# Attention beside mLSTM: running maxima spread by DMA, two key-query banks, weights per direction one step ahead, gates beneath the projections

**Profiler page.** One profiled execution on the slowest core, in us unless ns is written; L12 is line 12 of the kernel. 1 busy time (PEld: TensorE's weight loads), 2 busy tenths in 40 slices (PEclk: granted clock), 3 DMA queues, 4 the chain that ended last, 5 costly groups with the idle time before them and its releaser, 6 DMA issues.

```text
span 2221.2 us, 25447 instructions
## 1 busy us (share of the span) xinstructions
PE 2025.3 (91%) x10581; PEld 1586.5 (71%) x10581; DVE 899.7 (41%) x1263; ACT 776.7 (35%) x1130; POOL 253.9 (11%) x327
## 2 busy tenths in 40 slices
PE   5999999988999786999999989999997897879997
PEld 2677777845886563777778758887883785659997
DVE  1423332255546535323322263333226554355544
ACT  3422222235435434222222252222224534335433
POOL 3011110021550001111110000000002360010000
PEclk7899999988998897999999989999998997589999
DMA  8355543343310023655543433332334330054653
GB/s 269 114 171 165 171 146 118 101 118 76 77 55 4 1 82 90 188 172 161 173 138 99 113 113 95 95 95 80 93 95 119 74 95 20 1 151 134 187 159 111
DMA packets 363778, 250.86 MB, mean 113 GB/s; under 512 B 30242, under 2 KB 341876, under 8 KB 363664
## 3 DMA queue, kind: packets, MB, share of 16 engines
q1 hardware_dynamic: 343024, 179.80, 29.5%
q0 software_dynamic: 20640, 69.44, 9.6%
HBM read 248.15 MB, written 1.05 MB: 112 GB/s over the span
## 4 chain that ended last, share of the span: by engine, by line
PE 80%; ACT 8%; DVE 7%; DMA 2%; issue 2%; SPq 1%; POOLq 0%; POOL 0%; DVEq 0%; ACTq 0%
PE bank L303 22%; PE bank L304 21%; PE bank L305 21%; PE bank L1392 3%; ACT tmp_b L613 2%; PE bank L1705 2%; PE bank L1423 1%; PE bank L1416 1%; ACT u_hi L617 1%; DVE w_lo L287 1%; PE bank L1639 1%; PE bank L1687 1%; DVE rstd L889 1%; PE bank L1627 1%; ACT w_hi L279 1%
## 5 line engine op out<-in xcount | busy, mean ns | idle before, releaser
L303 PE MATMUL bank<-u_hi,w_hi 128*128 128x512 f32 (+2 forms) x1872 | 698.3, 373 | 52.0 <-DVE u_lo L906 18.5
L304 PE MATMUL bank<-u_lo,w_hi 128*128 128x512 f32 (+2 forms) x1872 | 686.9, 367 | 0.0
L305 PE MATMUL bank<-u_hi,w_lo 128*128 128x512 f32 (+2 forms) x1872 | 686.1, 367 | 0.0
L287 DVE TENSOR_TENSOR w_lo<-raw,w_hi 128x2048 fp32r<-128x2048 f32 (+2 forms) x182 | 373.7, 2053 | 324.2 <-ACT w_hi L279 323.9
L303 PEld LDWEIGHTS bank<-u_hi,w_hi 128*128 128x128 f32 (+1 forms) x1872 | 359.9, 192 | 158.7 <-issue 56.7
L305 PEld LDWEIGHTS bank<-u_hi,w_lo 128*128 128x128 f32 (+1 forms) x1872 | 360.0, 192 | 58.2 <-issue 1.4
L304 PEld LDWEIGHTS bank<-u_lo,w_hi 128*128 128x128 f32 (+1 forms) x1872 | 360.7, 193 | 51.8
L279 ACT ACTIVATE w_hi<-raw 128x2048 fp32r<-128x2048 f32 (+2 forms) x182 | 311.3, 1711 | 164.0 <-PE bank L305 143.4
L434 POOL DMA_DIRECT2D ada_slot<-in_ada_w_dram x128 | 92.6, 725 | 1582.6 <-PE bank L1392 1271.5
L303 PE MATMUL bank<-ht_hi,w_hi 128*128 128x512 f32 (+1 forms) x704 | 256.8, 365 | 10.2 <-DVE ht_lo L932 8.2
L304 PE MATMUL bank<-ht_lo,w_hi 128*128 128x512 f32 (+1 forms) x704 | 256.1, 364 | 0.0
(11 more groups left out here) (235 smaller groups left out, 1658.2 us busy)
## 6 DMA issues: line engine op xcount, KB each, us to landing
ada_slot<-in_ada_w_dram POOLq DMA_DIRECT2D x128, 512.0 KB, 4.4
raw<-in_ffn_wg_dram SPq DMA_DIRECT2D x88, 512.0 KB, 4.0
raw<-in_ffn_wu_dram SPq DMA_DIRECT2D x88, 512.0 KB, 5.3
raw<-in_ffn_wd_dram SPq DMA_DIRECT2D x64, 384.0 KB, 3.6
raw<-in_ffn_wd_dram SPq DMA_DIRECT2D x64, 320.0 KB, 4.1
raw<-in_w_in_dram SPq DMA_DIRECT2D x32, 512.0 KB, 5.1
ada_first<-in_ada_w_dram SPq DMA_DIRECT2D x4, 2048.0 KB, 20.8
raw<-in_w_in_dram SPq DMA_DIRECT2D x16, 256.0 KB, 4.8
```

The lines of the kernel that those rows point to most:

```text
L287: nc.vector.tensor_tensor(w_lo[s][:, 0:size], raw[s][:, 0:size], w_hi[s][:, 0:size].bitcast(F32), ALU.subtract).then_inc(lo_ready[s], 1)
L303: nc.tensor.matmul(acc, wh, xh, start=first, stop=False)
L304: nc.tensor.matmul(acc, wh, xl, start=False, stop=False)
L305: return nc.tensor.matmul(acc, wl, xh, start=False, stop=last)
```

**Old kernel.**

| | before |
|---|---|
| median of 3 runs (lowest to highest) | 2219.59 us (2216.94 to 2227.08) |
| profiled execution's own time / its span | 2222.99 us / 2221.2 us |
| PE busy | 2025.3 us, 91% of the span |
| DVE / ACT / POOL busy | 899.7 / 776.7 / 253.9 us |
| `mixing` of layer 0, first scores to first output-projection matmul | 665.25 to 786.09 us |
| `mixing` of layer 1, the same | 1839.14 to 1950.82 us |

**Computes.**

```python
def token_mixing(u, uc, ...):
    pl = split_cols(u @ w_in + b_in); pc = split_cols(uc @ w_in + b_in)
    y_a = windowed_attention(rope(q), rope(k), v, kc, vc, sink)        # 8 heads
    y_b = silu(pl[6]) * head_layernorm(gla, gla_g)                     # gated linear attention, both directions
    qk = silu(centred_dwconv(concat([p[9], p[10]]), conv_w))           # 3 taps
    o_c = bidirectional(mlstm_chunked, (q, k * C_DH ** -0.5, v), gates)  # 4 heads, both directions
    y_c = sigmoid(pl[13]) * head_layernorm(o_c, mlstm_g)
    y = concat([y_a, y_b, y_c]) @ w_out

# mLSTM in the parallel form that the kernel uses, for one head and direction:
#   b = cumsum(log_f); a = log_i - b; g = running max of a (the row "g_max")
#   W[s, t] = exp(a[s] - g[t]) * (k[s] . q[t]) / 8   for s before t
#   hid[t] = sum_s W[s, t] v[s] / max(|sum_s W[s, t]|, exp(-(b + g)[t]))
```

**Change tried.** The row of running maxima is written to DRAM by SP once per layer and read back as a broadcast over 128 partitions into SBUF (`g_all`), one DMA per head and direction; the matmuls of `shifts` and their PSUM bank go, and the masking subtraction goes from VectorE to GpSimd. The freed bank is a second key-query bank. `weights` counts per direction, and `decays`, `keys_queries` and `weights` start one step earlier in the loop, `decays(0)` ahead of it. Of the 3-tap convolution, the keys' half goes from GpSimd to VectorE. The four Silu of queries and keys, Silu and Sigmoid of the gates, and the transposes of the gate columns run beneath the last four projection tiles. The tiles come in another order (values of mLSTM last), and the transposes of these values go to the first step of the loop.

```diff
-             COL_MK, COL_MK + P, COL_MV, COL_MV + P, COL_GG, COL_GG + P, COL_OG, COL_OG + P]
+             COL_MK, COL_MK + P, COL_GG, COL_GG + P, COL_OG, COL_OG + P, COL_MV, COL_MV + P]
+ROPE_AT = 17
...
-        S_BANK, T_BANK, PV_BANK, G_BANK, KQ_BANK, NUM_BANK = 0, 2, 4, 5, 6, 7
+        S_BANK, T_BANK, PV_BANK, KQ_BANK, NUM_BANK = 0, 2, 4, 5, 7
+        GATE_BANK, MV_BANKS = 5, (7, 4)
... SP
+                sp.wait_ge(mixer["gate_row"], 14)
+                for d in range(2):
+                    row = (2 * layer + d) * C_HEADS
+                    sp.dma_start(g_rows[row:row + C_HEADS, 0:T], g_max[32 * d:32 * d + C_HEADS, 0:T]).then_inc(g_stored, 16)
+                def spread(x):
+                    h, d = x // 2, x % 2
+                    row = (2 * layer + d) * C_HEADS + h
+                    wait(sp, mixer["w_ready"], x - 1)
+                    sp.dma_start(g_all[d][:, 0:T], g_rows[row:row + 1, 0:T].to_broadcast([P, T])).then_inc(g_loaded[d], 16)
+                sp.wait_ge(g_stored, 32 * (layer + 1))
+                sp.wait_ge(mixer["rope_step"], 9)
+                spread(0)
+                spread(1)
...
+                    if u == KT // 2 - 1:
+                        for hd in range(2, 2 * C_HEADS):
+                            spread(hd)
... GpSimd: the convolution's loop over 4 tiles becomes one over 2, and
+            def shifts(layer, T):
+                for x in range(2 * C_HEADS):
+                    d = x % 2
+                    pool.wait_ge(g_loaded[d], 16 * (C_HEADS * layer + x // 2 + 1))
+                    wait(pool, m["w_ready"], x - 1)
+                    nc.gpsimd.tensor_tensor(xg[d][:, 0:NQ, :], band[:, 1 - d, :].unsqueeze(1).to_broadcast([P, NQ, P]),
+                                            g_all[d][:, 0:T].rearrange("p (a b) -> p a b", b=P), ALU.subtract).then_inc(m["xg_ready"], 1)
... ACT
+                elif t == ROPE_AT:
+                    act.wait_ge(m["conv"], 6)
+                    act.wait_ge(m["conv_k"], 6)
+                    (four Silu of qk_conv, Silu of the two GG tiles)
+                elif t == ROPE_AT + 2:
+                    (Sigmoid of the two OG tiles, then a_col and em_col from GATE_BANK)
-                elif t == N_PROJ - 1:
-                    act.wait_ge(m["conv"], 12)
-                    (four Silu of qk_conv)
...
-                    h, step = i // per_head, i % per_head
-                    if step == 0:
+                    h, step = (i + 1) // per_head, (i + 1) % per_head
+                    if step == 0 and h < C_HEADS:
                         decays(2 * h)
...
-                nc.scalar.activation(proj[:, T_GG:T_GG + 2, 0:T], proj[:, T_GG:T_GG + 2, 0:T], ACT.Silu).then_inc(m["qk_ready"], 1)
-                nc.scalar.activation(proj[:, T_OG:T_OG + 2, 0:T], proj[:, T_OG:T_OG + 2, 0:T], ACT.Sigmoid).then_inc(m["qk_ready"], 1)
... DVE
-                def shifted(x):
-                    ... (reads bank[G_BANK], writes xg)
-                def weights(h, grp):
+                def weights(h, grp, d):
...
+                    dve.wait_ge(m["kq_done"], n + 1)
+                    dve.wait_ge(m["w_ready"], 2 * h + d + 1)
+                    src = bank[KQ_BANK + n % 2][:].rearrange("p (s t) -> p s t", s=2)
...
+            def keys_convolution(layer, m):          # at tile ROPE_AT - 1
+                for n, tap in enumerate((1, 0, 2)):
+                    for j in range(2, 4):
+                        (tap 1: tensor_scalar; taps 0 and 2: one scalar_tensor_tensor each)
... PE
-                def shifts(x):
-                    nc.tensor.matmul(bank[G_BANK][:], ident[0:64, row:row + 1].to_broadcast([64, P]), g_max[:], start=True, stop=True)
                 def keys_queries(h, grp):
...
-                    wait(pe, m["p_ready"], n_groups * h + grp)
+                    if n >= 2:
+                        pe.wait_ge(m["p_ready"], pair_done(T, (n - 2) // n_groups, (n - 2) % n_groups, 1))
...
-                pe.wait_ge(m["vm_ready"], 2)
-                pe.wait_ge(m["qk_ready"], 4)
+                pe.wait_ge(m["rope_step"], 9)
                 for i in range(N + 2):
-                    h, step = i // per_head, i % per_head
+                    h, step = (i + 1) // per_head, (i + 1) % per_head
...
+                    if i == 0:
+                        turn_values()
+                        pe.wait_ge(m["qk_ready"], 4)
+                        pe.wait_ge(m["gate_col"], 2)
+                        keys_queries(0, 0)
+                        if per_head == 2:
+                            keys_queries(0, 1)
+                    if i == 1:
+                        pe.wait_ge(m["vm_ready"], 2)
+                    if step < 2 and 0 < h <= C_HEADS:
+                        numerators(2 * h - 2 + step)
+                    if per_head == 4 and step < 2 and h < C_HEADS:
+                        keys_queries(h, step)
                     if 1 <= i <= N:
                         turn(i - 1)
                     if i >= 2:
                         values(i - 2)
+                    if per_head == 4 and step == 2 and h < C_HEADS:
+                        keys_queries(h, 2)
+                    if per_head == 2 and step == 0 and h < C_HEADS:
+                        keys_queries(h, 0)
                         keys_queries(h, 1)
```

More of the change, by code:

```diff
@@ L205, in hybrid_block_kernel @@
         (qk_conv,) = overlay(HT_AT + T_GK * TILE, 4 * TILE, [("qk_conv", [P, 4, TOK], F32)])
-        w_c = overlay(HT_AT + T_MQ * TILE, 6 * TILE, [(f"w_c{i}", [P, 3, 2, LAT], F32) for i in range(2)])
+        w_c = [[overlay(HT_AT + t * TILE, TILE, [(f"w_c{d}{e}", [P, 2, LAT], F32)])[0] for e, t in enumerate(ts)]
+               for d, ts in enumerate(((T_MQ, T_MQ + 1, T_MK), (T_MK + 1, T_V, T_SMALL)))]
         xg = overlay(TMP_AT, 2 * TILE, [(f"xg{i}", [P, TT, P], F32) for i in range(2)])
+        g_all = overlay(TMP_AT + 2 * TILE, 2 * TILE, [(f"g_all{i}", [P, TOK], F32) for i in range(2)])
+        g_rows = nc.dram_tensor("g_rows", [DEPTH * 2 * C_HEADS, TOK], F32).ap()
         n_att = A_HEADS * TT
         (rope_tmp,) = overlay(TMP_AT, 4 * TILE, [("rope_tmp", [P, 5, LAT], F32)])
-        (prob0, prob1, pt0, pt1, den_inv, row_max, neg_max, row_sum, sink_exp, neg_sink, a_col, em_col, c_den, *ml_ln) = overlay(
+        (prob0, prob1, pt0, pt1, den_inv, row_max, neg_max, row_sum, sink_exp, neg_sink, c_den, *ml_ln) = overlay(
             U_AT, U_SIZE, [*((f"probs{i}", [P, A_GROUPS, TOK], F32) for i in range(2)),
@@ L230, in hybrid_block_kernel @@
         unit_used = [sem(f"unit_used{s}") for s in range(2)]
+        g_loaded = [sem(f"g_loaded{s}") for s in range(2)]
+        g_stored = sem("g_stored")
         ada_loaded = [sem(f"ada_loaded{s}") for s in range(2)]
@@ L406, in _ @@
                             sp.dma_start(dst[:, :, g, :], q_src[:, :, g, t - T_Q + w, :]).then_inc(raw_loaded[s], 16)
+                T = width(layer, 1)
+                sp.wait_ge(mixer["gate_row"], 14)
[11 more added lines that the diff above has]
+                spread(1)
                 att_rows = w_out[layer][0:A_HEADS * A_DIM].rearrange("(g j d) f -> g d j f", g=A_GROUPS, j=Q_TILES)
@@ L529, in convolution @@
                 for tap in (1, 0, 2):
-                    for j in range(4):
-                        Tj = T if j < 2 else TOK
+                    for j in range(2):
                         w = vec2[layer][:, V_CONV + 4 * tap + j:V_CONV + 4 * tap + j + 1]
-                        dst, src = view(qk_conv[:, j, 0:Tj], Tj), view(proj[:, T_MQ + j, 0:Tj], Tj)
+                        dst, src = view(qk_conv[:, j, 0:T], T), view(proj[:, T_MQ + j, 0:T], T)
                         if tap == 1:
@@ L568, in _ @@
             convolution(1, LAT)
+            shifts(1, LAT)
             pool.wait_ge(mixer["y_tok_ready"], 2)
@@ L722, in gla_after @@
                             .then_inc(m["gla_cput"], 1)
-                elif t == T_GG + 1:
+                elif t == ROPE_AT:
+                    act.wait_ge(m["conv"], 6)
+                    act.wait_ge(m["conv_k"], 6)
+                    for j in range(4):
+                        Tj = T if j < 2 else TOK
+                        nc.scalar.activation(qk_conv[:, j, 0:Tj], qk_conv[:, j, 0:Tj], ACT.Silu).then_inc(m["qk_ready"], 1)
+                    act.wait_ge(m["proj_ready"], T_GG + 2)
+                    nc.scalar.activation(proj[:, T_GG:T_GG + 2, 0:T], proj[:, T_GG:T_GG + 2, 0:T], ACT.Silu).then_inc(m["qk_ready"], 1)
+                elif t == ROPE_AT + 1:
                     act.wait_ge(m["v_turned"], 3)
@@ L726, in gla_after @@
                     head_norm(m, gla_ln, "gla_ln", "gla_sqrt", T // LAT)
-                elif t == N_PROJ - 1:
-                    act.wait_ge(m["conv"], 12)
-                    for j in range(4):
-                        Tj = T if j < 2 else TOK
-                        nc.scalar.activation(qk_conv[:, j, 0:Tj], qk_conv[:, j, 0:Tj], ACT.Silu).then_inc(m["qk_ready"], 1)
+                elif t == ROPE_AT + 2:
```

(127 more changed lines are left out.)

76 lines of the change are left out of this document (30 added, 46 removed).

**Effect.** The edit saved 2.7% of the run time.

| | before | after |
|---|---|---|
| median (lowest to highest) | 2222.2 us (2216.94 to 2227.08, 4 runs) | 2162.61 us (2157.31 to 2170.67, 4 runs) |
| ratio, 95% interval | | 0.9732 (0.9706 to 0.9757) |
| profiled execution's own time / its span | 2222.99 / 2221.2 us | 2166.82 / 2164.7 us |
| mean granted TensorE clock | 0.934 | 0.950 |

A forecast was written before the change was run, and what follows sets the result against it. In the mixing stages TensorE and the waits between it and the elementwise engines were taken to share the path. Savings of 20 us (layer 0) and 24 us (layer 1), less 7, make 37 us: 2183 us, range 2158 to 2206.

The forecast's parts named there:

- the start: Start of each layer's mixing stage: removing a table load and four Silu from the path saves 3 us per layer.
- The spreading matmuls: Mixing stages: removing the matmuls that spread the maxima saves 8 us of path in layer 0, 13.7 us in layer 1.
- The waits: Mixing stages: two key-query banks and the earlier step remove 8 us in layer 0; 7 of 22.1 us TensorE idle in layer 1.
- The clock: Layer 1's mixing stage, clock averaging 0.64: a better clock could add more gain; no size given.
- The charge of 7 us: Taken off the gain: 7 us for late broadcasts, GpSimd's masking and stalls of ScalarE beneath the projections.
- The way to slower: Layer 0's mixing stage: clock falls from 0.84 to 0.5, remaining matmuls grow 57 us, ending near 2240 us; slower had chance 0.05.

**Why the prediction was right in direction and too small.**

The prediction was 2183 us, 37 us less than the 2219.59 us it started from; 2162.61 us were measured, 59.6 us less than the 2222.2 us beside it. That lies in the range that was given, 2158 to 2206 us, near its lower end. In the profiles the change's own part is 48.2 us: 13.9 and 39.1 us in the two mixing loops, less 4.8 us in the projections ahead of them; another 7.0 us came at the program's start, where the change does nothing. Layer 0's loop gave 3 us less than forecast, layer 1's 18 us more, and the start went the other way, so the total is closer than its terms.

**The main cause.** The change frees TensorE in the mixing loops, and its parts need each other. Spreading the maxima by DMA takes 16 matmuls off TensorE. That part alone, put into the kernel before, gained nothing (2223.41 us, ratio 1.0002): TensorE then waited 13.6 us for the weights in the single key-query bank of layer 1, where it had waited 6.4 us, and the spreads delayed the output weights; with these loaded first it gained 13.1 us (2210.15 against 2223.26 us). The PSUM bank that the spread frees, used as a second key-query bank on top of the spread alone, brought 30.4 us (2193.03 us). This bank is the largest single step. Undoing only the step ahead in the changed kernel cost 18.0 us (2180.65 us); in the profiles that made layer 1's loop 10.4 us longer and layer 0's 4.7 us shorter. Some 12 us more lie between these two kernels and belong to the gates beneath the projections, the tile order, the keys' convolution and the weights per direction, which were not taken apart. With all in place, putting the spreading matmuls back as dead work cost 24.6 us (2187.23 us). So the removal of these matmuls is worth more once the waits are closed, and the bank that helped to close them was free because of the removal.

**The spreading matmuls: 8 us in layer 0 and 13.7 us in layer 1.** Right in size as work: their records filled 10.5 and 13.6 us before, and the dead ones cost 24.6 us by the medians. That the total agrees is in part chance, as with the dead ones layer 0's loop was 12.6 us longer and layer 1's only 4.5 us. What the prediction did not see is that this term is not independent of the waits: alone it was worth nothing, or 13.1 us with the output weights loaded first.

**The waits: 8 us in layer 0 and 7 us of 22.1 in layer 1.** Mis-sized, in opposite ways. TensorE's idle time in layer 0's loop fell by 2.0 us (20.7 to 18.7), in layer 1's by 13.0 us (19.6 to 6.6). For layer 0 the prediction took the 12.4 us that the weight loads of the key-query products idled; the matmuls themselves waited 6.8 us there and 2.2 us after the change, and new waits for softmax and for the head before took that gain back.

**The clock: left out of the sum.** This is the step that failed most. The prediction saw that layer 1 ran at a mean of 0.64 and wrote that a better clock "could add more", with no figure. In layer 1's loop TensorE's busy time fell by 26.1 us, 13.6 us of it the spreading matmuls; the other 12.5 us are the same matmuls at a mean clock of 0.78 instead of 0.63, net of the 2.0 us of value transposes that came into the loop. Together 13.6 + 13.0 + 12.5 make the 39.1 us by which this loop fell, where the prediction had 13.7 + 7. The Trainium skill, in "TensorE: Matmul & The Clock Gate", Part 1, says that the array is throttled by default and that activity releases the throttle. The trace agrees in direction: before, the clock fell from 1.00 to 0.50 as TensorE idled 3.4 us at layer 1's first scores and went up and down after that; in the changed kernel its mean was 0.95 from 1846 us on, and 0.99 to 1.00 in the whole loop where the output weights were loaded first. Against that, 24.9 us without a gap in TensorE's records ran at 0.50 in the changed kernel's layer 1.

**The start: 3 us saved in each layer.** Wrong, and with the wrong sign: the way from the first projection tile to the first scores became 1.9 and 2.9 us longer. The Silu did move beneath the projections, but the output weights now stand behind the spreads on SP; in the profiled execution ScalarE waited 2.2 and 8.2 us to split them, and TensorE idled 5.5 and 7.1 us before the first scores. In layer 1 the clock fell with it: the first 24.9 us of the loop ran at 0.50. With that load issued first the wait before layer 1's first scores was 0.8 us and its loop 54.3 us instead of 66.7 in the profile; by the medians (2158.01 us against 2162.61) the gain is not resolved. The same move on the kernel with the spread alone gave 13.3 us.

**The charge of 7 us** for late broadcasts, GpSimd's masking and ScalarE's stalls. Neither of the first two shows as a direct wait of TensorE in the loops; the third did come, as the 1.9 and 2.9 us just told.

**The way to slower**, a clock that falls in layer 0 because TensorE has less to do: it rose there, from 0.85 to 0.94. Less work did not make TensorE less busy: it filled 81% of this loop before and after (90.76 of 111.44 us, 78.80 of 97.54 us).

GpSimd's subtraction takes 1.27 us for 128x512 where VectorE's masking took 0.69 us. The Trainium skill, in "GPSIMD Engine Reference", 4.1 Engine selection, puts two-input elementwise work on GpSimd at about twice VectorE's time; the trace has 1.84 times, with VectorE reading the row from PSUM and GpSimd from SBUF. No wait of TensorE in the loops is put down to it; GpSimd is idle for 89.9 of the 97.5 us of layer 0's loop.

**What to carry to other kernels.**

Taking work off the engine that is busiest can gain little or nothing while that engine only waits longer for the next hand-over; look for what the removal frees (here a PSUM bank) and spend it on that hand-over in the same change. Where the granted clock is below full in a stage that alternates work and waits, put a figure on it: the matmuls that stay get shorter too when the waits close. And a small DMA that must wait for a buffer belongs behind, not ahead of, loads on the same queue that another engine needs in its program order: putting the loads first gave 13.3 us in one kernel here, and in the other no gain that the medians resolve.

**What the runs showed of the hardware.**

In layer 1's loop of the changed kernel TensorE's records fill 24.94 of 24.94 us from 1821.06 to 1846 us, and the granted clock is 0.50 all through it; its mean is 1.00 from 1850 to 1880 us. In the kernel before, from 1900 to 1938 us, TensorE was busy 35.61 of 38 us at 0.51. The ends of matmuls are modelled in these records, so a filled stretch need not be TensorE at its peak. What raised the clock in the end was not tried.

The clock at the program's very beginning differs between executions with the same work: 0.50 from 40 to 60 us in the profile before and 0.76 in the one after, and the first projection tile came 7.0 us earlier. Of the other six, the two at 0.58 and 0.67 have that tile at 505.5 and 505.1 us, and the four at 0.76 at 500.3 to 503.6 us. Two profiles are best compared from a mark behind such a stretch.
